# Attention probabilities scaled on ScalarE, final scaling in pairs of chunks, and six orders moved in a one-layer hybrid decoder step

## What was changed

ScalarE takes the multiplication by 1/sum for every attention unit, at the start of the next step, ahead of its copy of the transposes; VectorE keeps the sum and the reciprocal. In the last part all gains go to ScalarE, right behind each square, and VectorE multiplies two chunks in one instruction. Six orders move: the split of input chunk 7 of tile 0 ahead of the low part of weight slot 1; the low part of weight slot 2 to GpSimd; the sum of squares of A, tile 1, ahead of the low part of output weight slot 1; the norm of x, tile 0, one output job later; the first evacuation of the third FFN chunk into the first `up_half`; and two evacuations of the last down projection into the convolution ahead of them.

```diff
     put(OUT_JOB0 + 1, ("pv", UNITS - 1), "V")
-    for o, name in ((3, "C1"), (5, "A2"), (8, "C2"), (18, "X0")):
+    for o, name in ((3, "C1"), (5, "A2"), (8, "C2"), (19, "X0")):
         put(OUT_JOB0 + o, ("norm", name[0], int(name[1])), "A")
...
         neg_max_ready, exp_done, probs_ready = sem("neg_max_ready"), sem("exp_done"), sem("probs_ready")
+        sums_ready = sem("sums_ready")
         trans_done, probs_t_ready = sem("trans_done"), sem("probs_t_ready")
...
             pool.wait_ge(h_ready, X_SPLITS)
+            pool.wait_ge(w_lo_ready, 2)
+            lo(2)
             pool.wait_ge(sq_ready, NT)
...
+            def rescale(u):
+                b, low = u % 2, WIN if u < G else 0
+                act.wait_ge(sums_ready, u + 1)
+                for c in range(HG):
+                    ins = nc.scalar.activation(probs[b][:, c, low:], probs[b][:, c, low:], ACT.Copy, scale=sums[b][:, c:c + 1])
+                ins.then_inc(probs_ready, 1)
             def probs_t_copy(u):
...
             for i in range(UNITS):
+                if i:
+                    rescale(i - 1)
                 if i >= 2:
...
                     hi(SPLIT_AT[i])
+            rescale(UNITS - 1)
             probs_t_copy(UNITS - 2)
...
                     x2_hi(*X2_AT[o])
-                if o == 18:
+                if o == 19:
                     root(("norm", "X", 0), rstd[:, tile(0)], D)
...
                         fin_root(t - 1)
-                    if t < NT - 2 or t == NT - 2 and m < FIN_POOL:
-                        fin_gain(t, m)
+                    fin_gain(t, m)
             fin_root(NT - 1)
...
             V.tensor_tensor(w_lo[0][:, h1_], raw[0][:, h1_], f32(w_hi[0][:, h1_]), ALU.subtract).then_inc(w_lo_ready, 1)
-            x_split(0, range(2, 7))
+            x_split(0, range(2, KD))
             w_lo_ffn(1)
-            x_split(0, range(7, KD))
             x_split(1, range(KD))
...
             sq_tree("x", 1, KD, sq_x[1])
-            w_lo_ffn(2)
             sq_tree("x", 2, KD, sq_x[2])
...
             evac(5, x_pad[:, 3:], samples(x_pad, 4)[:, :, 3])
+            dve.wait_ge(w_lo_ready, 3)
             w_lo_ffn(3)
...
             def rescale(u):
-                b, low = u % 2, WIN if u < G else 0
+                b = u % 2
                 dve.wait_ge(exp_done, u + 1)
                 link(V.tensor_tensor(sums[b], sums[b], sink_exp[b], ALU.add))
-                link(V.reciprocal(sums[b], sums[b]))
-                for c in range(HG):
-                    ins = V.tensor_scalar(probs[b][:, c, low:], probs[b][:, c, low:], sums[b][:, c:c + 1], None, ALU.mult)
-                ins.then_inc(probs_ready, 1)
+                V.reciprocal(sums[b], sums[b]).then_inc(sums_ready, 1)
...
             c_lo(0)
+            sq_tree("A", 1, HG, sq_a01)
             w_lo_ffn(OUT_SLOT0 + 1)
-            sq_tree("A", 1, HG, sq_a01)
             for o in range(NT * KD):
...
                 link(ffn_conv(2 * n + 1, pad_u, yu_c, i))
+                if i is None and n == 0:
+                    carry_in(2, pad_g)
+                    ffn_evac(FFN_JOB0 + 6, 0, pad_g, None)
                 dve.wait_ge(silu_done, n + 1 if i is None else i * 2 + (n + 1))
...
             up_half(0)
-            carry_in(2, pad_g)
-            for t in range(NT):
+            for t in range(1, NT):
                 ffn_evac(FFN_JOB0 + 6 + t, t, pad_g, None)
...
                                             in1=conv_tmp[:, n], op0=ALU.mult, op1=ALU.add))
+                if t == NT - 1:
+                    down_evac(24 * LOOPS + 1)
                 end = min(hi_, SEQ)
...
-                ins = V.scalar_tensor_tensor(out=x_sb[:, m, tile(t)], in0=x_sb[:, m, tile(t)], scalar=gain_fin[:, m:m + 1],
-                                             in1=rstd[:, tile(t)], op0=ALU.mult, op1=ALU.mult)
-                if m % 2:
-                    ins.then_inc(y_last_ready, 1)
+                dve.wait_ge(fin_gain_done, KD * t + m + 2)
+                V.tensor_tensor(x_sb[:, m:m + 2, tile(t)], x_sb[:, m:m + 2, tile(t)],
+                                rstd[:, tile(t)].unsqueeze(1).broadcast_to([P, 2, TW]), ALU.mult).then_inc(y_last_ready, 1)
+            def end_down_evacs(lo, hi):
+                for d in range(lo, hi):
+                    down_evac(d + 24 * LOOPS)
...
                     V.tensor_copy(ffn_st[:, 16 * (2 * NF - 1):].rearrange("p (b k) -> p b k", b=NS), samples(pad_u, 3)[:, :, 1:3])
+                    end_down_evacs(0, 1)
                 last_conv(t)
...
                 V.tensor_tensor(h_lo[:, 1, tile(t)], act_f2[:, tile(t)], f32(h_hi[:, 1, tile(t)]), ALU.subtract).then_inc(act_split, 1)
-
-            def end_down_evacs(lo, hi):
-
-                for d in range(lo, hi):
-                    down_evac(d + 24 * LOOPS)
...
                 end_u_tile(t)
-            end_down_evacs(0, 4)
+            end_down_evacs(2, 4)
             w_lo_ffn(END_SLOT0 + 5)
...
             dve.wait_ge(fin_rstd_ready, NT - 1)
-            for m in range(FIN_POOL, KD):
+            for m in range(FIN_POOL, KD, 2):
                 fin_scale(NT - 2, m)
...
             dve.wait_ge(fin_rstd_ready, NT)
-            for m in range(KD):
+            for m in range(0, KD, 2):
                 fin_scale(NT - 1, m)
```

## What the kernel has to compute

```python
def decoder_layer(x, ...):
    z = rmsnorm(x, g_mix) @ w_in                       # 1024 -> 2048
    q, k, v, lru_x, lru_g, sc_b, sc_c, sc_u = split(z)
    a_out = attn(q, k, v, sinks)                       # window 128, 8 heads, blocks of 128 queries
    b_out = rglru(causal_conv4(lru_x)) * gelu(lru_g)
    c_out = sc_b * causal_conv3(sc_c * sc_u)
    x = x + concat(norm(a_out), norm(b_out), norm(c_out)) @ w_out
    up = causal_conv3(rmsnorm(x, g_ffn) @ w_up)        # 1024 -> 2 x 2816
    u, gt = split(up)
    return x + (silu(gt) * u) @ w_down
y = rmsnorm(decoder_layer(x), g_final)

def sink_softmax(s, sink):
    m = max(max(s), sink)
    p = exp(s - m)
    return p / (sum(p) + exp(sink - m))
```

## Baseline

| what | value |
|---|---|
| median of three runs (lowest to highest) | 1124.47 us (1124.35 to 1124.54) |
| the profiled execution's own time | 1124.28 us |
| its span | 1122.5 us |
| TensorE matmul busy | 1099.5 us (98%) |
| VectorE, ScalarE, GpSimd busy | 795.8, 332.8, 18.8 us |
| 220 to 260 us, in 40 us: TensorE, VectorE, ScalarE busy | 39.83, 37.85, 27.98 us |
| one VectorE add over 128x688 at 259 us | 0.87 us |
| TensorE's wait for the low part of weight slot 2 | 0.3 us |

### Its profile

One profiled execution on the slowest core, in us unless ns is written; L12 is line 12 of the kernel. 1 busy time (PEld: TensorE's weight loads), 2 busy tenths in 40 slices (PEclk: granted clock), 3 DMA queues, 4 the chain that ended last, 5 costly groups with the idle time before them and its releaser, 6 DMA issues.

```text
span 1122.5 us, 18120 instructions
## 1 busy us (share of the span) xinstructions
PE 1099.5 (98%) x6996; PEld 1069.2 (95%) x6996; DVE 795.8 (71%) x1524; ACT 332.8 (30%) x538; POOL 18.8 (2%) x30
## 2 busy tenths in 40 slices
PE   7999999999999999999999999999999999999995
PEld 6999988888999999999999999999999999999994
DVE  6963788998977866757666667565666667576778
ACT  7443445576456211111111111111111111111243
POOL 0000000000000000000000000000000000000004
PEclk9999999999999999999999999999999999999998
DMA  6311210125442111111111111111111111111104
GB/s 250 103 38 34 94 39 20 38 77 201 140 147 79 39 57 39 40 54 47 47 37 56 50 44 37 56 37 56 37 56 37 56 37 42 52 53 42 38 16 151
DMA packets 25178, 72.17 MB, mean 64 GB/s; under 512 B 3472, under 2 KB 10000, under 8 KB 25104
## 3 DMA queue, kind: packets, MB, share of 16 engines
q1 hardware_dynamic: 24992, 71.45, 18.5%
q10 hardware_dynamic: 144, 0.15, 0.1%
HBM read 66.76 MB, written 5.87 MB: 65 GB/s over the span
## 4 chain that ended last, share of the span: by engine, by line
PE 90%; DVE 6%; ACT 1%; issue 1%; DMA 1%; SPq 0%; DVEq 0%; ACTq 0%
PE psum L1538 70%; PE psum L1745 7%; PE psum L1575 2%; PE psum L1604 2%; PE psum L1606 2%; PE psum L1605 2%; PE psum L1691 1%; PE psum L1641 1%; PE psum L1681 1%; DMA x_sb<-in_x 1%; PE psum L1629 1%; PE psum L1591 1%; DVE zb L1432 0%; DVE att L1443 0%; DVE zb L975 0%
## 5 line engine op out<-in xcount | busy, mean ns | idle before, releaser
L1538 PE MATMUL psum<-h_hi,w_hi 128*128 128x344 f32 x1176 | 379.2, 322 | 0.5 <-DVE zb L1308 0.5
L1538 PE MATMUL psum<-h_lo,w_hi 128*128 128x344 f32 x1176 | 376.2, 320 | 0.0
L1538 PE MATMUL psum<-h_hi,w_lo 128*128 128x344 f32 x1176 | 376.1, 320 | 0.0
L550 ACT ACTIVATE w_hi<-raw 128x1024 fp32r<-128x1024 f32 x88 | 93.1, 1058 | 447.6 <-PE psum L1538 424.2
L1538 PEld LDWEIGHTS psum<-h_hi,w_hi 128*128 128x128 f32 x1176 | 221.2, 188 | 1.9 <-issue 0.8
L1538 PEld LDWEIGHTS psum<-h_lo,w_hi 128*128 128x128 f32 x1176 | 221.1, 188 | 0.9
L1538 PEld LDWEIGHTS psum<-h_hi,w_lo 128*128 128x128 f32 x1176 | 221.4, 188 | 0.0
L1349 DVE TENSOR_TENSOR x_sb<-psum,x_sb 128x344 f32<-128x344 f32 x240 | 121.6, 515 | 79.6 <-PE psum L1538 79.5
L1538 PE MATMUL psum<-act_hi,w_hi 128*128 128x344 f32 x480 | 153.9, 321 | 1.0 <-DVE x_sb L1349 1.0
L1538 PE MATMUL psum<-act_hi,w_lo 128*128 128x344 f32 x480 | 154.5, 322 | 0.0
L1538 PE MATMUL psum<-act_lo,w_hi 128*128 128x344 f32 x480 | 153.7, 320 | 0.0
(11 more groups left out here) (240 smaller groups left out, 1560.7 us busy)
## 6 DMA issues: line engine op xcount, KB each, us to landing
raw<-in_w SPq DMA_DIRECT2D x106, 512.0 KB, 3.2
x_sb<-in_x SPq DMA_DIRECT2D x8, 516.0 KB, 4.9
out_y<-x_sb SPq DMA_DIRECT2D x12, 344.0 KB, 2.5
x_sb<-in_x SPq DMA_DIRECT2D x2, 1376.0 KB, 11.4
x_sb<-in_x SPq DMA_DIRECT2D x4, 344.0 KB, 5.4
zb<-in_ck SPq DMA_DIRECT2D x1, 512.0 KB, 3.6
zb<-in_cv SPq DMA_DIRECT2D x1, 512.0 KB, 4.5
out_k_old<-in_k_keep SPq DMA_DIRECT2D x1, 508.0 KB, 5.8
```

Of the source, the lines that this page charges most:

```text
L550: nc.scalar.activation(split_hi[split_of(s)][:, :], raw[s % RAW][:, :], ACT.Copy).then_inc(w_hi_ready, 1)
L1538: ins = mm(out, a, b, start=(at == 0), stop=(at == n - 1))
```

## On the chip

About level: a run takes 0.29% more time than it did.

The changed kernel takes 1128.31 us (median of 8 runs, 1127.05 to 1129.00), the kernel before 1124.68 us (8 runs, 1124.35 to 1126.07). The ratio is 1.0029, with a 95% interval of 1.0020 to 1.0037: slower by some 3.3 us by the ratio, 3.6 us by the medians. The time lies above the range of 1121.3 to 1126.7 us, and the likeliest case, no clear change, did not come.

The account below looks back on a forecast made before the run. The prediction took TensorE to bound the kernel, busy 1099.5 of 1122.5 us. From 1124.5 us it took off 2.4 us of gains and added 1.9 us of new wait, giving 1124.0 us, range 1121.3 to 1126.7.

Parts of the forecast that it names:

- the likeliest case: Whole kernel: time within 0.2% of the kernel before, chance 0.51; faster by over 0.2% had 0.31, slower 0.18.
- TensorE bounds the kernel: Whole kernel: TensorE busy 1099.5 of 1122.5 us, so only ending its few waits or shortening the end brings time.
- the last stretch: Final scalings: four double-width ones save 0.6 us, ScalarE's gains delay the last sum by some 0.4, leaving 0.2 us.
- the relief of VectorE: Attention steps: moving the multiplication frees VectorE of 1.1 us a step, which TensorE doesn't feel.
- The moved orders and the pairs: Five moved orders end TensorE waits for 2.2 us, paired final scalings leave 0.2 us; all gains together 2.4 us.
- The multiplication on ScalarE costs 1.9 us: Output job 0: TensorE gets 1.9 us of new wait because merged_c comes later, behind a rescale too.
- steps 13 to 15: ScalarE's attention steps without room for 1.7 us more, as they also hold merged parts, squares, a root, a weight split.
- The shift of `merged_c`: ScalarE, ahead of output job 0: merged_c should come 1 to 4 us later than at 256.16 us.
- VectorE's earlier maxima: Attention steps: maxima coming earlier on VectorE give back some of merged_c's delay of 1 to 4 us; no separate size.
- The other side: From step 13 on: ScalarE stays saturated, transposes' copies come late, TensorE loses 5 us, giving 1127.1 us; no separate chance.

## Afterwards

### Why the prediction was wrong

The measured time is 1128.31 us against 1124.68 us before; the forecast was 1124.0 us, made of gains of 2.4 us and a new wait of 1.9 us.

**The main cause of the slowdown is the place of the multiplication by 1/sum in ScalarE's program.** It stands at the head of each step and needs VectorE's sum and reciprocal, which come late in VectorE's step, and everything behind it on ScalarE waits for that and then for its 1.7 us: the copy of the transposes, the roots, and the rounding of the C part (`merged_c`), on which the output projection waits. At 216 us ScalarE was idle for 3.18 us with transposes there to be copied. With the multiplication back on VectorE and all else kept, the kernel took 1122.01 us, some 6 us less than with it at that place. With the same work on every engine, and only the multiplication put behind the copy, the roots and `merged_c`, the kernel took 1122.64 us (ratio to before 0.9980, 0.9970 to 0.9989).

Point by point:

- *TensorE bounds the kernel, so only its waits and the last stretch count, and it does not feel the relief of VectorE.* Right but for 0.3 us: a wait of that size at 158 us went when the multiplication left VectorE. In the times VectorE's 19.3 us less of work bought nothing: with the multiplication on ScalarE for the first nine units and on VectorE for the rest the kernel took 1121.98 us, with all on VectorE 1122.01 us.
- *The moved orders and the pairs bring 2.4 us.* Right as a sum, by luck in its parts: with the multiplication back on VectorE and all else kept, the kernel took 1122.01 us beside 1124.46 us of before, 2.5 us less. Set matmul against matmul with the kernel before, the evacuations put into the last convolution brought 1.2 us and not 0.7, the FFN evacuation 0.7 and not 0.4, the chunk 7 split 0.7 and not 0.5, the sum of squares of A 0.4 and not 0.3, and the later norm of x, put at nothing, 0.4. The low part of weight slot 2 on GpSimd cost 0.1 instead of bringing 0.3, as a new wait of 0.5 us came up ahead of it. And the last stretch cost 0.8 us instead of bringing 0.2: the last sum of squares came later, behind ScalarE's added gains, and the scaling, down from 3.99 to 3.23 us, bought nothing, because the stores of y, landing 0.94 us apart in both kernels, ended the kernel.
- *The multiplication on ScalarE costs 1.9 us.* This is the step that failed. Three waits of 1.0, 0.9 and 2.8 us came up, 4.7 us together (0.2 us of the last was there before), and in the profiled execution a stretch at half clock that cost another 2.4 us. By the times the multiplication cost some 6 us (1128.31 us against 1122.01).
- *The reason given: steps 13 to 15 have no room, most steps have.* Room was counted as busy time. The first wait, at 222 us, came from step 11, ahead of steps 13 to 15, where ScalarE had idle time and spent it standing. ScalarE was busy for 35.03 of 40 us at 220 to 260 us in the changed kernel, where TensorE was idle for 2.9 us, and for 36.90 with the multiplication placed further back, where TensorE was as busy as before the change (39.83 us). Too much work was the wrong mechanism. The shift of `merged_c`, forecast as 1 to 4 us, was 3.76 us, and that it now stands behind a multiplication had been seen: 1.6 us of the shift are that multiplication's own time, 0.4 us its wait for the reciprocal, and 1.8 us lateness from the steps ahead. But the wait that this gave TensorE was 2.8 us and not 1.9, and with the same amount of work placed behind `merged_c` it was 0.2 us.
- *VectorE's earlier maxima give some of it back.* No gain from them shows here. VectorE then waited for ScalarE in turn: it stood 2.5 us for a late root at 243 to 246 us, which delayed the evacuation that TensorE waited 0.9 us for at 249 us.
- *The other side: 1127.1 us if TensorE loses 5 us.* Its size came, with 4.7 us of waits, though not through too much work, and it had been set too low because the clock was not in it. TensorE stood still from 259.05 to 261.88 us, the granted clock went from 2.4 to 1.2 GHz for 6.8 us, and its matmuls ran at half pace. With 18 matmuls whose result nobody reads put into that wait, nothing being ready sooner, the clock stayed at 2.4 GHz and the kernel took 1126.29 us, 2.0 us less by the medians. With the multiplication on ScalarE as the only change to the kernel before, three waits of the same sizes came and the time was 1129.76 us; its profiled execution had the wait and no fall of the clock, so the fall is not bound to come.

At 216 us the copies of the transposes, ready to run, did not pass the waiting multiplication for 3.18 us. The Trainium skill, "TensorE: Matmul & The Clock Gate", section "Architectural detail: the array is 16× 32×32, not 1× 128×128", states that "ACT/DVE are strict FIFO", first in, first out. The trace agrees.

The Trainium skill, "Perfetto Trace Analysis", section "Optimizing Scalar/DVE Operations", says that moving work from VectorE to ScalarE may make sense if VectorE is saturated. VectorE was near that here before the change, busy for 37.85 of 40 us at 220 to 260 us, and yet the runs show no gain from the move, even well placed (1122.64 us with it, 1122.01 us without, ratios to before 0.9980 and 0.9979): TensorE set the time and waited 0.2 us for VectorE in that stretch.

What stays open: why the same wait of 2.8 us brings the clock down in one execution and not in another; no run isolates that. Nor does a run separate the two parts of the wrong place, the wait for the reciprocal and the 1.7 us of the multiplication itself ahead of work that is ready. And that the stores took back the gain of the pairs is read from the two traces; no run has the pairs alone.

### What to carry to other kernels

When an operation moves to another engine, ask first what it waits for there and what stands behind it in that engine's program; busy shares don't show it, the idle time that a trace gives ahead of the instruction does (3.18 us here). Put an operation that waits for a late result behind the ones that are ready, above all where a third engine waits for those. And where TensorE is the bound, a new wait of some 3 us can cost nearly twice its length, since the clock may fall behind it (2.8 us of waiting and 2.4 us of half clock here). And where stores end the kernel, a faster last computation buys nothing: find out first what the last store waits for.

### What the runs showed of the hardware

- A pause of 2.8 us of TensorE, in a kernel that otherwise keeps it busy, was followed by 6.8 us at 1.2 GHz in the profiled execution of the changed kernel and by none in that of the kernel with the multiplication on ScalarE as its only change. The first cost 2.4 us, nearly as much as the wait itself.
- With matmuls whose result nobody reads in that pause, 18 of them in 3.00 us, the granted clock stayed 1.00 in the profiled execution.
- The last four stores of y, 344 KB each, landed 0.94 us apart in both kernels with the DMA engines busy throughout (a share of 1.0 in the stretches ahead of the last), so four scalings in 3.23 us in place of eight in 3.99 us did not end the kernel sooner.
- Two 128x344 products in one VectorE instruction of 128x688 elements take 0.8 us (3.23 us for four), two single ones 1.0 us (3.99 us for eight); the single ones also multiply by the gain.
- At the start, the clock rose to full 10.6 us into the span in the profiled execution of before and 12.0 us in that of after, with the first matmul at 7.45 and 7.30 us. That makes a difference of 0.7 us, and no part of the change explains it: the kernel with the multiplication back on VectorE had the rise at 10.6 us again, the one with it on ScalarE as its only change at 11.9 us, and the one with 18 added matmuls at 10.8 us.
